# Swapping the loop order of one ScalarE copy in an HGRN2 scan: chunks inside, values outside

### What is the reference?

```python
def step(S, xs):
    dec, kv = xs
    return dec[..., None] * S + kv, S
s_final, s_starts = lax.scan(step, s0, (chunk_decay, chunk_kv))
o_inter = einsum("bhntk,nbhkv->bhntv", qc * exp(bcum), s_starts)
o = o_intra + o_inter
```

### Which lines change?

The two loops of the copy's access patterns are swapped. Before, the inner loop ran over 64 values of one chunk: it read float32 elements 8 apart (32 bytes) and wrote 64 bf16 elements next to one another. After, the inner loop runs over the 7 chunks of one value: it reads 7 float32 elements next to one another, of every 8, and writes bf16 elements 128 apart (256 bytes). The same 448 elements on each of 64 partitions are copied to the same places; the number of instructions, the function, the waits and the signals are the same.

```diff
     for hh in range(2):
         hp = slice(64 * hh, 64 * hh + 64)
-        act.e.activation(out=K.Sbd[u][hp, c0:c0 + 7, hp], in_=apx(K.St[u][hp, c0:c0 + 1], [[1, 7], [8, 64]]), func=AF.Copy).then_inc(
+        act.e.activation(out=apx(K.Sbd[u][hp, c0, 64 * hh:64 * hh + 1], [[1, 64], [128, 7]]), in_=apx(K.St[u][hp, c0:c0 + 1], [[8, 64], [1, 7]]), func=AF.Copy).then_inc(
             *S["sbf"].up((l, J, u)))
```

### What does the profiler show before the change?

How to read it: one execution, slowest core, us unless ns; L and a number is a source line. 1 busy time by engine, 2 the same in 40 slices (tenths; PEclk the granted TensorE clock), 3 DMA queues, 4 the chain that set the end, 5 groups by cost and what they waited for, 6 DMA issues and landing times.

```text
span 3040.6 us, 36029 instructions; the slowest of 8 cores (3036.9 to 3040.6 us)
## 1 busy us (share of the span) xinstructions
PE 2397.3 (79%) x12024; PEld 1057.4 (35%) x12024; DVE 1435.7 (47%) x1738; ACT 916.5 (30%) x1311; POOL 1138.2 (37%) x1109
## 2 busy tenths in 40 slices
PE   0346666667799999999975676656779999999997
PEld 0122223222344434444433232322233444444443
DVE  0337767557743352222244776755675335222225
ACT  0454445432222241101125444443222224110111
POOL 1555434423864441101145544442276444100111
PEclk9878777788999999999987887778899999999999
DMA  9301121312442436424333112131234332433333
GB/s 196 47 2 17 16 30 30 44 30 29 42 84 29 84 35 74 56 28 42 66 102 42 17 16 30 30 45 30 29 30 86 38 78 21 46 46 31 35 45 111
DMA packets 263108, 143.57 MB, mean 47 GB/s; under 512 B 183696, under 2 KB 247952, under 8 KB 261904
## 3 DMA queue, kind: packets, MB, share of 16 engines
q0 software_dynamic: 237296, 95.80, 27.4%
q1 hardware_dynamic: 25632, 45.47, 4.9%
HBM read 218.15 MB, written 18.87 MB: 78 GB/s over the span
## 4 chain that ended last, share of the span: by engine, by line
PE 56%; DVE 19%; issue 10%; ACT 7%; POOL 4%; DMA 2%; another core or an unknown queue 1%; DVEq 1%; ACTq 0%; POOLq 0%
PE ps L710 36%; PE ps L1077 10%; DVE acc L1418 5%; PE ps L1035 3%; PE ps L1017 2%; DMA wp<-ada_w 1%; DVE wk L1602 1%; DVE sg_t L1521 1%; DVE PT L1517 1%; PE ps L611 1%; DVE ntmp L689 1%; PE ps L789 1%; DVE St L1384 1%; DVE lf_t L1533 1%
## 5 line engine op out<-in xcount | busy, mean ns | idle before, releaser
L710 PE MATMUL ps<-h,wp 128*128 128x512 bf16 x6272 | 1501.1, 395 | 301.7 <-ACT ug L1134 57.7
L710 PEld LDWEIGHTS ps<-h,wp 128*128 128x128 bf16 x6272 | 615.5, 101 | 1115.6 <-issue 464.7
L1745 DVE TENSOR_TENSOR act<-ps,sil 128x512 bf16<-128x512 f32 x176 | 121.3, 691 | 483.0 <-PE ps L710 473.8
L541 POOL DMA_DIRECT2D wp<-ffn_w x104 | 94.3, 911 | 628.4 <-PE ps L710 474.3
L1077 PE MATMUL ps<-act,wp 128*128 128x512 bf16 x1408 | 305.5, 379 | 4.1 <-DVE act L1745 4.1
L1341 ACT ACTIVATE sil<-ps 128x512 f32<-128x512 f32 x176 | 104.7, 597 | 643.2 <-PE ps L710 643.2
L1329 ACT ACTIVATE sg<-ps 128x512 f32<-128x512 f32 x256 | 153.0, 598 | 450.1 <-PE ps L710 321.6
L1418 DVE SCALAR_TENSOR_TENSOR acc<-upad,cpk_sb,acc 128x512 f32<-128x512 f32 x240 | 254.4, 1060 | 22.8 <-DVE acc L1418 1.4
L1690 DVE SCALAR_TENSOR_TENSOR x<-ps,mod,x 128x512 f32<-128x512 f32 x192 | 144.2, 751 | 241.7 <-PE ps L1077 194.4
L1121 ACT ACTIVATE Sbd<-St 64x448 bf16<-64x448 f32 x128 | 130.1, 1016 | 397.7 <-DVE St L1384 396.1
L1077 PEld LDWEIGHTS ps<-act,wp 128*128 128x128 bf16 x1408 | 137.4, 98 | 171.1 <-issue 5.9
(11 more groups left out here) (169 smaller groups left out, 2583.3 us busy)
## 6 DMA issues: line engine op xcount, KB each, us to landing
wp<-ada_w POOLq DMA_DIRECT2D x24, 1024.0 KB, 10.8
wp<-ffn_w POOLq DMA_DIRECT2D x88, 256.0 KB, 5.7
wp<-w_in POOLq DMA_DIRECT2D x76, 256.0 KB, 8.0
x<-xT SPq DMA_DIRECT2D x64, 256.0 KB, 12.5
wp<-ffn_w POOLq DMA_DIRECT2D x16, 704.0 KB, 8.0
xs<-x SPq DMA_DIRECT2D x4, 2048.0 KB, 6.3
x<-xs SPq DMA_DIRECT2D x4, 2048.0 KB, 12.6
yT<-yb SPq DMA_DIRECT2D x32, 256.0 KB, 2.4
```

What stands on the lines that cost most here:

```text
L710: i = K.pe.e.matmul(K.ps[bank][:], lhsT=wt[:, off + kc * step:off + kc * step + 128], rhs=K.h[:, kc, GS[g]], start=(kc == 0), stop=(kc == ...
L1745: dve.e.tensor_tensor(out=K.ffa[:, jj, GS[g]], in0=K.ps[2 * (u % 2) + 1][:], in1=K.sil[u % 2][:], op=ALU.mult).then_inc(*S["fact"].up((l, ...
```

### How long did it take before?

| what | value |
|---|---|
| time, median of 3 runs | 3044.9 us (3043.97 to 3045.25) |
| the profiled execution's own time | 3041.64 us |
| its span, slowest core | 3040.6 us |
| spans of the 8 cores | 3036.9 to 3040.6 us |
| granted TensorE clock, mean by core | 0.902 to 0.906 |
| TensorE matmul busy | 2397.3 us, 79% |
| VectorE busy | 1435.7 us, 47% |
| ScalarE busy | 916.5 us, 30% |
| GpSimd busy | 1138.2 us, 37% |

### What was expected?

No engine was taken as full; a chain hopping between TensorE, VectorE and ScalarE bounds the mixers. Of 22 us of copies on it, at most 9 us could go, 5 to 6 expected: from 3045 to 3039 us, range 3029 to 3051.

### What happened to the run time?

Run time went up by 2.9%.

The changed kernel takes 3133.0 us where the kernel before takes 3044.9 us: a ratio of 1.0289 with a 95% interval of 1.0269 to 1.031, so 88 us or 2.9% slower. (Executions in which a die was slowed at a lower granted clock are left out, and each time here is the mean of the others; the medians of all four executions of each kernel are 3133.8 and 3045.1 us.)

A forecast was written before the change was run, and what follows sets the result against it.

The forecast's parts named there:

- the read: Mixer-stage copy, 1016 ns: the read with a step of 8 elements is the cost; dense, about 600 ns a copy.
- the write with a step costs nothing of its own: Mixer-stage copy: assumed the new 256-byte write step adds nothing, so each of 128 copies saves 0.42 us.
- slow rival: Mixer copies: write step costs more than the read's, assumed 1.5 us a copy; 14 us more, 3059 us; chance of slower 0.20.
- what lies on the path: Both layers' mixers: copies hold 1.5% of the chain, 22 us together; at most 9 us to gain, 5 to 6 expected.
- the first unit had no more than about 0.2 us to give in a job: First unit's copies: the exponential behind also needs VectorE's scan, so it can move by about 0.17 us only.

### Why was the prediction wrong?

**The cause of the measured outcome.** The bf16 write with a step of 256 bytes costs far more than the float32 read with a step of 32 bytes that it replaced: 1626 ns a copy against 441. With the write made dense and all else as in the change, the copy took 575 ns instead of 2201 and the kernel 3023.8 us instead of 3133.0. ScalarE's longer time is enough for the whole loss: making the old copies twice took 137 us more of it, with no stepped write, and cost 79 us; the change took 152 us more and cost 88, 58% in both. Worked out over 448 elements, against those 575 ns ("dense, runs of 7" reads 7 of every 8 elements):

| read | write | ns a copy | added, ns an element |
|---|---|---|---|
| dense, runs of 7 | dense | 575 | 0 |
| dense, runs of 7 | step 4 bytes | 706 | 0.29 |
| step 32 bytes, runs of 64 (before) | dense | 1016 | 0.98 |
| dense, runs of 64 | step 32 bytes | 2115 | 3.44 |
| dense, runs of 7 | step 256 bytes (the change) | 2201 | 3.63 |

Why a stepped write costs this is not shown by any run. The Trainium skill, page "Advanced Engine Details and Errata", section "SBUF Cachelines", gives SBUF lines of 16 bytes and a penalty where every access meets a different line. The trend agrees with it, 706 ns at 4 bytes and 2115 ns at 32 bytes; that at a step of 32 bytes this bf16 write pays 3.5 times what the float32 read pays is only in the measurements.

**Right: the read.** The prediction held that the read with a step made the copy dear, and that without it the copy would take about 600 ns. With read and write dense it took 575 ns.

**Wrong: "the write with a step costs nothing of its own".** This is the step that failed, and it turned the sign: the stepped write costs 1.63 us a copy, where the prediction put it at nothing. No row of the kernel before has ScalarE writing with a wide step, so the traces could not give this price. The prediction's slow rival, which assumed 1.5 us for a copy with such a write, had the direction; the copy took 2.2 us.

**Wrong: what lies on the path.** The prediction took the copy's share of the chain of waits, 1.5% or 22 us in two layers, as what a faster or a slower copy can act on. It forecast a gain of 5 to 6 us for a copy of 600 ns; with read and write dense, at 575 ns, the kernel gained 18.7 us. It gave its slow rival 14 us for 0.48 us a copy, 29 us for each us; the change lost 88 us for 1.185 us, 74 us for each us. Two readings of the chain went wrong.

First, the chain books a queued instruction only in part. Here is a pair of copies of the kernel before in the chain (start, duration, what), between the scan and the next instruction:

```profile
682.26 1.23 DVE St L1384
...
683.63 0.07 ACT Sbd L1121
...
683.75 0.93 issue
684.68 1.00 ACT Sbd L1121
```

ScalarE's timeline has two copies back to back there, 2.05 us from 683.63. The 0.93 us called "issue" are the first of them at work. In the changed kernel the same pair has a piece of 2.09 us:

```profile
724.29 0.07 ACT Sbd L1121
...
724.42 2.09 issue
726.51 2.19 ACT Sbd L1121
```

Laid over ScalarE's timeline in the two mixer stages, the chain before has the copies at work for about 49 us, not 22: 23 us under their own name and 26 us as "issue". About 42 of the 49 us belong to the second unit's copies and 7 to the first unit's. This fits the gain of the dense copy: 0.441 of 1.016 us, on 42 us, is 18 us (an estimate; no run made only one unit's copies dense). It fits more roughly what the second unit's copies alone lost when they took the changed order: 1.185 of 1.016 us, on 42 us, is 49 us, and 43 were measured.

Second, where two engines end nearly together the chain shows only one of them. Shares of the chain in the first layer's mixer stage, before (141 to 729 us) and after (139 to 772 us):

```profile
by line: issue 18.8%; PE ps L710 13.6%; DVE acc L1418 12.6%; DVE PT L1517 2.9%; DVE sg_t L1521 2.8%; DVE St L1384 2.5%; DVE lf_t L1533 2.0%; ACT Sbd L1121 1.9%; DVEq L54 1.6%; POOL tn L1806 1.5%; PE ps L789 1.5%; DVE ps L1377 1.5%; POOL tn 
```

```profile
by line: issue 20.9%; PE ps L710 12.1%; DVE acc L1418 9.7%; ACT Sbd L1121 8.1%; DVE St L1384 3.6%; DVE lf_t L1533 1.9%; DVE ps L1377 1.4%; DVEq L54 1.4%; PE ps L789 1.4%; POOL tn L1806 1.4%; POOL tn L1808 1.4%; ACT L1134 1.2%; ACT L1275 1.2
```

Before, VectorE's masking product (L1517) and scan (L1521), which run beside the first unit's copies, held 2.9% and 2.8%, 34 us of 588. After, they are not among the listed shares, and the copy went from 11 us (1.9%) to 51 us (8.1% of 633); "issue" grew from 111 to 132 us. The first unit's copies had been next to the path all along: behind them ScalarE runs an exponential that also needs the scan. Laid out as above for both layers, the chain has them at work for 7 of their 66 us before and for about 99 of 141 us after. How much stood between shows in the wait of the exponential for the scan, here in three kernels (total us, times): before, with the changed copy, and with read and write dense.

```profile
  DVE sg_t L1521: 14.6, 31
```

```profile
  DVE sg_t L1521: 4.6, 2
```

```profile
  DVE sg_t L1521: 41.3, 32
```

Only 14.6 us in 32 jobs stood between the copies and the exponential, and a slower copy used up 10 us of them; the other 4.6 us are the first job of each layer, ahead of any copy. The other way the slack grows: of 28 us that the first unit's copies save when read and write are dense (64 x 0.441 us), 27 became waiting for the scan. So the prediction's claim that the first unit had no more than about 0.2 us to give in a job holds for a faster copy, but it was no bound on a slower one.

**Where it passed on.** With only one unit's copies changed, the kernel lost 43 us, whichever unit it was, of 75.8 us that these copies grew: 57%. Making the old copies twice, with no stepped write at all, passed on 58%, and the change 58%. The two units pass it on by different ways. Here are three waits for ScalarE (total us, times, longest) in the kernel before, with the first unit's copies alone changed, and with the second unit's:

```profile
POOL dk L1858 <- ACT e L1266: 77.9, 30, 4.0
DVE ucp L1441 <- ACT tmpc L1194: 11.2, 6, 1.9
PE ps L710 <- ACT sgl L1275: 53.1, 10, 11.0
```

```profile
POOL dk L1860 <- ACT e L1268: 139.8, 30, 6.1
DVE ucp L1443 <- ACT tmpc L1196: 24.5, 6, 4.3
PE ps L710 <- ACT sgl L1277: 52.0, 10, 9.3
```

```profile
POOL dk L1860 <- ACT e L1268: 78.2, 30, 4.0
DVE ucp L1443 <- ACT tmpc L1196: 11.2, 6, 1.9
PE ps L710 <- ACT sgl L1277: 76.1, 10, 13.4
```

The first unit's copies delay the exponential (`e`) and `tmpc`, a ScalarE copy that VectorE's convolution work needs; the second unit's delay the silu (`sgl`). How much of each loss goes through each wait is not shown. What absorbed the other 42% was not isolated either; VectorE's convolution taps, which fell from 12.6% of 588 us to 9.7% of 633 us on the chain (74 to 61 us), may be the place for a part of it.

### What carries over to other kernels?

Before swapping a stepped read for a stepped write, measure one instruction of each: at a step of 32 bytes the bf16 write on ScalarE added 3.4 ns an element, the float32 read 1.0 ns. In a copy like this one, keep the wide step on the read side unless both sides can be dense. And a small share of the chain of waits is no bound on what a slower instruction can cost. Look at how long the other work that the next instruction needs has been done when it ends, and whether a piece of "issue" ahead of it is a queued instruction at work.

### What did the runs show of the hardware that was not expected?

A ScalarE copy of 448 float32 to bf16 took 575 ns with a dense write and a read of 7 of every 8 elements; its 64 inner runs of 7 cost nothing visible beside the 613 ns of a dense instruction of 512. A step of 4 bytes on its write cost 131 ns, one of 32 bytes 1540 ns, one of 256 bytes 1626 ns: from 32 bytes on, eight times the step and much shorter runs changed little. The kernel's time did not tell 575 from 706 ns (3023.8 and 3024.4 us, each known to about 6 us). For the first unit's copies the exponential's wait for the scan took up the difference (41.3 us at 575 ns, 33.4 us at 706); for the second unit's it is 64 x 0.131 = 8 us, of which some 5 us would pass on at the 57% above: too little to tell.
